# First large expert gathered from unsorted positions, small experts gathered in their pair, tables on 32 partitions, each up block behind its gate block

### Which function is being tuned?

```python
logits = xt.astype(jnp.float32) @ w_router.astype(jnp.float32) + b_router.astype(jnp.float32)
probs = jax.nn.softmax(logits, axis=-1)
top_p, top_e = lax.top_k(probs, TOP_K)            # 2 of 8 experts
top_p = top_p / jnp.sum(top_p, axis=-1, keepdims=True)
...
def swiglu(h, w_gate, w_up, w_down):              # 1024 -> 3584 -> 1024, for each expert
    return (jax.nn.silu(h @ w_gate) * (h @ w_up)) @ w_down
...
x = x + g_f * f                                   # then the final RMSNorm
```

### Which lines change?

The first large expert's pick is made by GpSimd from the unsorted positions, and its gather is 160 columns wide; the small expert's 64 columns are picked and gathered on their own, inside their pair, after the fourth gate block of the large one. In each half the up block of an expert follows its gate block at once, in the loads as in TensorE's program, so that the first 16 loads are those of expert 0 and 14 of them wait only for room in the ring. The `place` tables are spread to 32 partitions instead of 128, and VectorE makes each `place` matrix in four parts of 32 partitions. TensorE's turn of the sorted table stands behind the first gather.

```diff
--- before.py
+++ after.py
@@ -58,8 +58,8 @@
 HALVES = {"large": (0, 1), "small": (1, 0)}
-PHASES = tuple((role, kind, HALVES[role][f])
-               for kind, f in (("gate", 0), ("up", 0), ("gate", 1), ("up", 1), ("down", 0), ("down", 1)) for role in ROLES)
+PHASES = tuple((role, kind, HALVES[role][f]) for f in range(2) for role in ROLES for kind in ("gate", "up")) + tuple(
+    (role, "down", HALVES[role][f]) for f in range(2) for role in ROLES)
 DOWN_LOADS = (range(0, 8), range(8, DOWN_UNITS))
@@ -157,6 +157,7 @@
 GATHER_BANKS = (0, 1, 2, 3)
+SMALL_BANK = 7
 PLACE_BANKS = ((0, 1, 2, 3), (4, 5, 6, 7))
@@ -513,7 +514,7 @@
                     at = start % (RING * UNIT)
-                    if first and n == DT:
+                    if first and n == 2 * DT:
                         sp.wait_ge(on("flags_ready"), 1)
@@ -525,7 +526,9 @@
                         end += LOADS[n + 1][4]
-                    if (role, kind, i) != ("small", "gate0", 0):
+                    if first and n < RING:
+                        sp.wait_ge(ring_used, UNITS0 - (RING - 1 - n))
+                    elif (role, kind, i) != ("small", "gate0", 0):
                         sp.wait_ge(ring_used, base + (UNITS0 + loads_before(end)))
@@ -650,6 +653,11 @@
             g.tensor_copy(slot_row, slot_row.bitcast(I32)).then_inc(on("slots_ready"), 1)
+            pool.wait_ge(on("slots_ready"), 1)
+            pool.wait_ge(on("positions_masked"), 1)
+            for t in range(3):
+                ins = g.tensor_scalar(pick[t][:, 0:WIDE], slot_row[:, 0:WIDE], pm[:, t, 0:1], None, ALU.is_equal)
+            ins.then_inc(on("pick_ready"), 1)
@@ -831,10 +839,13 @@
                     act.wait_ge(on("gathered"), p * 4 + (b + 1))
-                    src = bank[b][:, 0:2 * BOTH].rearrange("p (t n) -> p t n", t=2)
-                    a.activation(xg[:, 2 * b:2 * b + 2, :], src, ACT.Copy).then_inc(on("xg_ready"), 1)
+                    src = bank[b][:, 0:2 * WIDE].rearrange("p (t n) -> p t n", t=2)
+                    a.activation(xg[:, 2 * b:2 * b + 2, 0:WIDE], src, ACT.Copy).then_inc(on("xg_ready"), 1)
             def pair_scalar(p, j, groups):
+                act.wait_ge(on("small_gathered"), p + 1)
+                a.activation(xg[:, :, WIDE:BOTH], bank[SMALL_BANK][:, 0:DT * SMALL].rearrange("p (t n) -> p t n", t=DT),
+                             ACT.Copy).then_inc(on("small_xg_ready"), 1)
                 for s in range(2):
@@ -860,14 +871,14 @@
             act.dma_start(new_c_sample[0, :, CTX - 1, :], new_c_rows[0:NS, 1, :]).then_inc(on("new_stored"), 16)
+            take_batch(0)
             act.wait_ge(on("pmT_ready"), 1)
             act.dma_start(pm_rows, pmT[:]).then_inc(on("pm_rows_stored"), 16)
-            take_batch(0)
             act.wait_ge(on("pm_rows_stored"), 16)
...
                 spread = pm_rows[i * NE:(i + 1) * NE, :].rearrange("e n -> (e n)").unsqueeze(0)
-                act.dma_start(dst.rearrange("p e n -> p (e n)"),
-                              spread.to_broadcast([P, NE * NT])).then_inc(on("tables_spread"), 16)
+                act.dma_start(dst[0:GRP].rearrange("p e n -> p (e n)"),
+                              spread.to_broadcast([GRP, NE * NT])).then_inc(on("tables_spread"), 16)
             act.wait_ge(on("flags_ready"), 1)
@@ -1143,8 +1154,9 @@
-            link(v.scalar_tensor_tensor(pm[:, :, 0:NE], src[:, 0:3 * NE].rearrange("p (t e) -> p t e", e=NE), 1.0,
-                                        mask[:], ALU.add, ALU.mult))
+            v.scalar_tensor_tensor(pm[:, :, 0:NE], src[:, 0:3 * NE].rearrange("p (t e) -> p t e", e=NE), 1.0,
+                                   mask[:], ALU.add, ALU.mult).then_inc(on("positions_masked"), 1)
+            dve.wait_ge(on("positions_masked"), 1)
             v.tensor_tensor(pm[:, :, NE:2 * NE], pr[:], wide3, ALU.mult)
@@ -1180,16 +1192,22 @@
-            def pick_matrix(p):
+            def pick_large(p):
                 for t in range(3):
-                    for r, here in enumerate((slice(0, WIDE), slice(WIDE, BOTH))):
-                        ins = v.tensor_scalar(pick[t][:, here], slot_row[:, here], pos_tab[:, t, bass.ds(p * 2 + r, 1)], None,
-                                              ALU.is_equal)
+                    ins = v.tensor_scalar(pick[t][:, 0:WIDE], slot_row[:, 0:WIDE], pos_tab[:, t, bass.ds(p * 2, 1)], None,
+                                          ALU.is_equal)
                 ins.then_inc(on("pick_ready"), 1)
+            def pick_small(p):
+
+                for t in range(3):
+                    ins = v.tensor_scalar(pick[t][:, WIDE:BOTH], slot_row[:, WIDE:BOTH], pos_tab[:, t, bass.ds(p * 2 + 1, 1)],
+                                          None, ALU.is_equal)
+                ins.then_inc(on("small_pick_ready"), 1)
+
             dve.wait_ge(on("slots_ready"), 1)
-            pick_matrix(0)
+            pick_small(0)
             empty("turned", v.tensor_copy(pmT[:], wait_bank("turned")[0:2 * NE, 0:NT]))
@@ -1204,12 +1222,18 @@
                     for g in range(n):
-                        v.scalar_tensor_tensor(place[r * MOST["large"] + g], posb[:, bass.ds(i, 1), :].rearrange("p o n -> p (o n)"),
-                                               slot_col[:, r, bass.ds(pass_now[0], 1), g:g + 1].rearrange("p a b -> p (a b)"),
-                                               wgtb[:, bass.ds(i, 1), :].rearrange("p o n -> p (o n)"),
-                                               ALU.is_equal, ALU.mult).then_inc(on("place_ready"), step_of(g, n, MOST[role]))
+                        for q in range(QUAD):
+                            ins = v.scalar_tensor_tensor(place[r * MOST["large"] + g][q * GRP:(q + 1) * GRP, :],
+                                                         posb[0:GRP, bass.ds(i, 1), :].rearrange("p o n -> p (o n)"),
+                                                         slot_col[0:GRP, r, bass.ds(pass_now[0], 1), g:g + 1]
+                                                         .rearrange("p a b -> p (a b)"),
+                                                         wgtb[0:GRP, bass.ds(i, 1), :].rearrange("p o n -> p (o n)"),
+                                                         ALU.is_equal, ALU.mult)
+                        ins.then_inc(on("place_ready"), step_of(g, n, MOST[role]))
                 dve.wait_ge(on("gathered"), p * 4 + 4)
-                pick_matrix(p + 1)
+                pick_large(p + 1)
+                dve.wait_ge(on("small_gathered"), p + 1)
+                pick_small(p + 1)
                 for s in range(2):
@@ -1557,32 +1581,46 @@
             keep_on(10)
+            for bk in range(6):
+                pe.wait_ge(emptied[bk], bank_total[bk])
+
+            ring_flat = ring[:].rearrange("p s n -> p (s n)")
+            L, S = MOST["large"], MOST["small"]
+
+            def gather(p, banks=GATHER_BANKS):
+
+                pe.wait_ge(on("pick_ready"), p + 1)
+                for b in banks:
+                    for i in range(2):
+                        d = 2 * b + i
+                        for t in range(3):
+                            ins = t_.matmul(bank[b][:, i * WIDE:(i + 1) * WIDE], h_rows[:, t, d * P:(d + 1) * P],
+                                            pick[t][:, 0:WIDE], start=(i == 0 and t == 0), stop=(t == 2),
+                                            skip_group_check=True)
+                    ins.then_inc(on("gathered"), 1)
+
+            def gather_small(p):
+
+                pe.wait_ge(on("small_pick_ready"), p + 1)
+                pe.wait_ge(emptied[SMALL_BANK], bank_total[SMALL_BANK])
+                pe.wait_ge(on("x_updated"), p * DT + DT)
+                for d in range(DT):
+                    for t in range(3):
+                        ins = t_.matmul(bank[SMALL_BANK][:, d * SMALL:(d + 1) * SMALL], h_rows[:, t, d * P:(d + 1) * P],
+                                        pick[t][:, WIDE:BOTH], start=(d == 0 and t == 0), stop=(t == 2),
+                                        skip_group_check=True)
+                ins.then_inc(on("small_gathered"), 1)
+
+            gather(0, GATHER_BANKS[:3])
+            pe.wait_ge(on("flags_ready"), 1)
+            passes = pe.value_load(flag[0:1, 2 * NE:2 * NE + 1], min_val=1, max_val=2)
+            gather(0, GATHER_BANKS[3:])
             pe.wait_ge(on("pm_ready"), 1)
...
             fill("turned", ins)
-            keep_on(8)
-            for bk in range(7):
-                pe.wait_ge(emptied[bk], bank_total[bk])
-
-            ring_flat = ring[:].rearrange("p s n -> p (s n)")
-            L, S = MOST["large"], MOST["small"]
-
-            def gather(p):
-
-                pe.wait_ge(on("pick_ready"), p + 1)
-                for b in GATHER_BANKS:
-                    for i in range(2):
-                        d = 2 * b + i
-                        for t in range(3):
-                            ins = t_.matmul(bank[b][:, i * BOTH:(i + 1) * BOTH], h_rows[:, t, d * P:(d + 1) * P], pick[t][:],
```

(18 more changed lines are left out.)

### Where does the old version spend its time?

How to read it: one execution, slowest core, us unless ns; L and a number is a source line. 1 busy time by engine, 2 the same in 40 slices (tenths; PEclk the granted TensorE clock), 3 DMA queues, 4 the chain that set the end, 5 groups by cost and what they waited for, 6 DMA issues and landing times.

```text
span 1340.0 us, 27732 instructions
## 1 busy us (share of the span) xinstructions
PE 1262.7 (94%) x12378; PEld 738.0 (55%) x12379; DVE 215.3 (16%) x595; ACT 121.9 (9%) x245; POOL 23.5 (2%) x113
## 2 busy tenths in 40 slices
PE   7899999999998889879889999998999998999996
PEld 3777788877885723226533446663333763442664
DVE  0298200000005501010020202002101002010002
ACT  2201310000002310000001000000000000000002
POOL 1000100000001000000000000000000000000000
PEclk9999999999999989879899999998999999999998
DMA  9999575656436389999999999899999999999992
GB/s 334 408 403 392 209 268 209 206 179 227 164 116 251 118 334 412 419 420 424 420 417 418 384 419 422 313 389 415 412 418 420 424 418 417 417 419 419 423 418 104
DMA packets 87885, 462.23 MB, mean 345 GB/s; under 512 B 8747, under 2 KB 12119, under 8 KB 52663
## 3 DMA queue, kind: packets, MB, share of 16 engines
q1 hardware_dynamic: 85937, 456.41, 85.3%
q10 hardware_dynamic: 1814, 3.85, 0.8%
HBM read 458.94 MB, written 2.24 MB: 344 GB/s over the span
## 4 chain that ended last, share of the span: by engine, by line
PE 81%; DMA 11%; issue 3%; DVE 2%; ACT 1%; POOL 1%; SPq 0%; DVEq 0%; ACTq 0%; POOLq 0%
PE bank L1622 31%; PE bank L1389 25%; PE bank L1647 15%; DMA ring<-in_w_exp_down_dram 8%; DMA ring<-in_w_exp_up_dram 4%; PE bank L1579 4%; PE bank L1358 2%; PE bank L1661 1%; PE bank L1282 1%; DVE xT L949 0%; PE bank L1514 0%; ACT MIX L882 0%; DVE BIG L421 0%; PE bank L1525 0%; PE bank L1342 0%
## 5 line engine op out<-in xcount | busy, mean ns | idle before, releaser
L1622 PE MATMUL bank<-ring,HT 128*32 128x512 f32 (+1 forms) x5120 | 502.6, 553 | 35.3 <-issue 19.9
L1622 PEld LDWEIGHTS bank<-ring,HT 128*32 128x32 f32 x5120 | 185.5, 112 | 349.5 <-issue 306.5
L1389 PE MATMUL bank<-HT,ring 128*128 128x264 f32 x1024 | 232.8, 389 | 2.5 <-POOL HT L621 2.5
L1389 PEld LDWEIGHTS bank<-HT,ring 128*128 128x128 f32 x1024 | 195.0, 191 | 42.8 <-issue 10.3
L1647 PE MATMUL bank<-ring,hid_t 128*32 128x256 f32 x2560 | 149.6, 381 | 2.4 <-DMA ring<-in_w_exp_down_dram 2.4
L1647 PEld LDWEIGHTS bank<-ring,hid_t 128*32 128x32 f32 x2560 | 86.3, 111 | 58.1 <-issue 8.3
L1389 PE MATMUL bank<-BIG,ring 128*128 128x264 f32 x480 | 107.3, 386 | 0.0
L1389 PEld LDWEIGHTS bank<-BIG,ring 128*128 128x128 f32 x480 | 91.3, 190 | 15.4
L1647 PE MATMUL bank<-ring,COND 128*32 128x256 f32 x1344 | 78.4, 388 | 4.8 <-DMA ring<-in_w_exp_down_dram 4.8
L1221 DVE TENSOR_TENSOR bank<-bank,hid_t 128x512 f32<-128x512 f32 (+1 forms) x22 | 13.9, 630 | 388.4 <-PE bank L1622 388.4
L1647 PEld LDWEIGHTS bank<-ring,COND 128*32 128x32 f32 x1344 | 43.7, 112 | 37.2 <-DMA ring<-in_w_exp_down_dram 8.0
(11 more groups left out here) (224 smaller groups left out, 504.8 us busy)
## 6 DMA issues: line engine op xcount, KB each, us to landing
ring<-in_w_exp_gate_dram SPq DMA_DIRECT2D x64, 1024.0 KB, 17.4
ring<-in_w_exp_up_dram SPq DMA_DIRECT2D x64, 1024.0 KB, 17.5
ring<-in_w_exp_down_dram SPq DMA_DIRECT2D x64, 1024.0 KB, 22.2
ring<-in_w_ada_dram SPq DMA_DIRECT2D x48, 1024.0 KB, 13.4
ring<-in_w_exp_gate_dram SPq DMA_DIRECT2D x64, 768.0 KB, 16.1
ring<-in_w_exp_up_dram SPq DMA_DIRECT2D x64, 768.0 KB, 16.6
ring<-in_w_exp_down_dram SPq DMA_DIRECT2D x32, 1536.0 KB, 21.9
ring<-in_w_in_dram SPq DMA_DIRECT2D x10, 1024.0 KB, 25.6
```

What stands on the lines that cost most here:

```text
L1389: ins = t_.matmul(banks_of[label][:, 0:NT], w[:, k, f * P:(f + 1) * P], src(k0 + k), start=(k0 + k == 0), stop=(k0 + k == k_tiles - 1))
L1622: ins = t_.matmul(bank[GATE_BANKS[role][g]][i * GRP:(i + 1) * GRP, 0:cols], xg[:, k, c0:c0 + GRP], w[:, :, i * cols // QUAD:(i + 1) * cols ...
```

### What were the times without the change?

| | |
|---|---|
| median of 3 runs | 1340.33 us (1338.91 to 1340.57) |
| profiled execution | 1342.06 us, its span 1340.0 us |
| TensorE matmul (PE) busy | 1262.7 us, 94% |
| VectorE (DVE), ScalarE (ACT), GpSimd (POOL) busy | 215.3, 121.9, 23.5 us |
| moved by DMA | 462.23 MB, mean 345 GB/s |
| the chain that ended last | PE 81%, DMA 11%, issue 3%, DVE 2% |

### Faster or slower?

New time over old: 1.0061, so slower.

The changed kernel takes 1348.68 us (median of 5 runs, 1345.63 to 1349.79) against 1340.33 us before: the ratio is 1.0061, with a 95% interval of 1.0047 to 1.0076. It is 8.4 us slower, and 1332 us had been forecast.

The account below looks back on a forecast made before the run. It took weights to bound pair 0's end, TensorE pair 1, and weights again pair 3. Stream gain 11 us minus 4 in pair 1, plus about 1, gave 8 us: 1332 us, 1326 to 1338 in 8 cases of 10.

Parts of the forecast that it names:

- The first expert matmul comes about 9 us earlier: Routing's handover to the experts: GpSimd's pick from unsorted positions and a 160-column gather bring this matmul to near 469 us.
- the rival of a slow pick: Before the first expert matmul: GpSimd's pick is slow, prefetch gives 2 us, pair 1 takes 4, end 1343; no separate chance.
- The stream gains 11 us, with 3 us for the small gather already taken off: Start of the experts: the weight stream resumes past the full-ring point near 471 instead of 485.5 us; 11 us gained.
- The gain reaches the end of pair 0: End of pair 0: the 11 us of stream arrive there, since TensorE waits there for down weights.
- Pair 1 pays 4 us: Pair 1, TensorE without a break: two-part gather about 2 us more, small expert's SiLU wait about 1 us twice.
- Pairs 2 and 3 hide such costs, because pair 3 waits for weights: Pairs 2 and 3: costs like pair 1's do not show, as pair 3 waits for weights again at 1222 us.
- The last gather, being shorter, gives back about 1 us: Last gather: being shorter, it gives back a little, entered in the sum as plus about 1 us.
- Larger swings of the ring may cost one more: Weight ring, named with pair 1's costs: larger swings may cost one more us.

### Why was the prediction wrong?

The main cause of the 8.4 us is the small expert's gather inside its own pair. It takes TensorE off the weights for 5.5 us in the first gate block of every pair. In pairs 0 to 2 the weight ring is full there, so the stream of weights falls off too (in pair 2 to nothing for 2 us) and cannot make the time up. With one joint gather put back into the down block from pair 1 on, and pair 0's small gather before the loop, the kernel took 1340.95 us against 1340.45 us of the kernel before beside it, where the changed kernel had taken 1348.68 against 1340.33: the loss was gone. With 24 products of the same size that nobody reads added to the kernel before, alone and at the same place, it took 1357.52 us, 17 us more; with them in the last up block of the pair, 1349.87 us.

- *The first expert matmul comes about 9 us earlier.* Right, and more: 466.0 instead of 477.8 us. Some 3 us of that may be chance, for the two kernels with these unread products, alike to the kernel before up to there, came to it at 476.8 and 475.0 us. GpSimd's three picks took 0.7 us each, so the rival of a slow pick did not come about.
- *The stream gains 11 us, with 3 us for the small gather already taken off.* This term was mis-sized. In that stretch the ring is full, so the stream gains what TensorE gains and no more. The gather of the small expert had been part of the 9.9 us before the first matmul; now it is 5.5 us behind it and has to be taken off in full. By 483.6 us the lead is about 6.4 us. By weights moved it is 2.3 MB at 672 us, 5.5 us of stream: all transfers together are 0.7 MB ahead, though the tables among them are 1.6 MB smaller.
- *The gain reaches the end of pair 0.* Only in part. The last down weights came 4.4 us earlier (661.83 instead of 666.21 us), but the 40 `place` products that followed took 4.4 us instead of 2.5. Behind its waits for down weights TensorE had a granted clock of 0.59 in 664 to 669 us, close to the lower of the two levels, 1.2 and 2.4 GHz. The kernel before had 0.62 in these microseconds, but its products came at 668.5, when the clock was back at 1.00 (668 to 671.5 us). Pair 1 started 1.5 us earlier.
- *Pair 1 pays 4 us.* Nearly: 5.6 us, 245.6 instead of 240.0. Split gathers take 6.7 and 5.5 us instead of 9.3 together, 2.9 us more. The wait between a small expert's gate and up block shows in the changed kernel (0.7 and 0.8 us idle), but with the new order alone, which has the same waits, pair 1 took 240.3 us, so the order by itself costs next to nothing there.
- *Pairs 2 and 3 hide such costs, because pair 3 waits for weights.* This is the step that failed. That TensorE waits for weights in pair 3 says that the stream sets the end, and the stream's time was lost earlier, where no wait of TensorE shows it: early in pairs 1 and 2, with the ring full. From 672 to 1000 us the stream ran at 378 GB/s instead of 400, 7.2 MB or 17 us less. After the lead of 5.5 us that leaves 11.7 us, and the first down block of pair 3 came 11.5 us late. With the joint gather put back, the stream in that stretch was at 399 GB/s again. Nor was there much room to hide in: the waits for weights in pair 3 of the kernel before are 5.1 us in all.
- *The last gather, being shorter, gives back about 1 us.* It took 6.7 instead of 9.3 us, 2.6 us less.
- *Larger swings of the ring may cost one more.* These come with the new order, each up block at once behind its gate block. It is a small part: alone it took 1341.18 us against 1338.95 (ratio 1.0010, interval 0.9998 to 1.0022). With the split gather it adds about 3 us: the old order put back alone gave a ratio of 1.0037 instead of 1.0061.

The count of bytes bears out the failed step in the other runs. Weights moved by 1000 us (all DMA bytes, with the 1.6 MB of smaller tables allowed for), against the kernel before: with the old order put back 3.2 MB short, 7.6 us of a stream of 418 GB/s, and the first down block of pair 3 was 6.9 us late; with the unread products in the first gate block 7.3 MB short, 17.4 us, and 17.0 us late; with the joint gather put back 0.6 MB ahead, 1.5 us, and 1.3 us early.

Two things stay open. No run parts the place of the small gather from the 2.9 us that its split adds: the unread products show that the place counts (7.7 us between the two places) and that added work costs at either. And the earlier start is worth nothing that the times show, even without the loss: with the joint gather put back the first expert matmul came at 473.6 us, 4.2 us earlier than in the kernel before and 1.4 us earlier than in the earlier of the two kernels with unread products; pair 2 still started 2.4 us earlier, and the time was the same within its interval, 1.7 us to either side. The unsorted pick was not tried with the old order and one gather.

### What carries over to other kernels?

Where a full buffer stands between a stream and its consumer, both can stop together, as they did here: work put in front of the consumer then costs its whole length, even if later rows show the consumer waiting for the stream. Ask where the ring is full, not only where TensorE waits, and count bytes moved by a given time: the stream stood still in pair 2, near 938 us, and TensorE first waited for weights after that at 1115 us, for 0.4 us. Work that moves from before a stage into the stage is not saved; here it came back with interest, because one gather in two parts took 12.2 us instead of 9.3 and the second part stood where the ring was full.

### What did the runs show of the hardware?

- A gather's time follows its columns down to a floor. 24 products take 9.28 us with 224 columns and 6.72 us with 160, both about 0.042 us a column, but 5.50 us with 64, where that rate gives 2.7. The Trainium skill says, in "TensorE: Matmul & The Clock Gate", section "Back-to-back issue gap", that "the per-MM spacing is set by *both* ops", weight load and matmul. The trace fits that: the products of 64 columns come 0.23 us apart, where their columns would give 0.11, and each has two loads of a 128x128 tile, recorded at 192 ns each and partly over one another. That the loads set this floor is argued from these rows, and no run shows it.
- The stretch named "issue" that stands in the chain of waits right before the first expert matmul, at the entry of the pair loop, was 5.2 to 5.8 us in the four kernels whose weight stream ran at about 400 GB/s in those microseconds (5.80 in the kernel before, 5.81 with the old order put back, 5.29 and 5.19 with the unread products), and 2.6 to 4.0 us in the three whose ring was already full (3.68 in the changed kernel, 2.55 with the new order alone, 3.97 with the joint gather put back). The Trainium skill, "Runtime: NRT & Kernel Launch", section "Instruction fetch mechanics", says that a taken branch outside the fetched window waits for a DMA fetch of its page. A fetch that competes with the stream would look like this, but no run isolates it.
